# Weight buffers at four different offsets modulo 256 bytes, in a two-block transformer on one core

## The diff under test

The raw, high and low buffers become four tiles each. The tiles of slots 0, 1, 2 and 3 begin at 0, 96, 192 and 224 modulo 256, the raw, high and low parts alike. The activations stay at multiples of 256 bytes, with the residual 512 bytes further on and the region of the other tiles 256 bytes lower. To make room, the rope table moves into that region, at a place that is free only in the second layer, and is loaded there before the copy of the residual to HBM, with a semaphore of its own.

```diff
-        raw = at("w_raw", [P, 4, GK, C], 0)
-        whi = at("w_hi", [P, 4, GK, C], 32, F32R)
-        wlo = at("w_lo", [P, 4, GK, C], 0, F32R)
-        x = at("x_res", [P, TT, D], 64)
-        pos = [80.0]
+        LO_AT = [0 + 0 / K, 8 + 96 / K, 16 + 192 / K, 24 + 224 / K]
+        HI_AT = [32 + 256 / K, 40 + 352 / K, 48 + 448 / K, 56 + 480 / K]
+        raw = [at(f"w_raw{j}", [P, GK, C], LO_AT[j]) for j in range(4)]
+        whi = [at(f"w_hi{j}", [P, GK, C], HI_AT[j], F32R) for j in range(4)]
+        wlo = [at(f"w_lo{j}", [P, GK, C], LO_AT[j], F32R) for j in range(4)]
+        X_AT = 64.5
+        x = at("x_res", [P, TT, D], X_AT)
+        pos = [X_AT + 16]
...
-        rope = small("rope_tab", [P, 2, 3, 32])
...
-        U = 87.5
+        U = 87.25
...
-        X0 = 64 - U
+        X0 = X_AT - U
...
+        rope = u("rope_tab", [P, 2, 3, 32], 17)
...
-            fetch("small", rope[:], a["rope"])
...
+            fetch("rope", rope[:], a["rope"])
 
             pool.dma_start(a["x_dram"], x[:]).then_inc(sem("x_saved"), 16)
...
-                sc.activation(whi[:, s % 4], raw[:, s % 4], ACT.Copy).then_inc(hi_made, 1)
+                sc.activation(whi[s % 4][:], raw[s % 4][:], ACT.Copy).then_inc(hi_made, 1)
...
+            dve.wait_ge(sem("ld_rope"), 16)
             dve.wait_ge(sem("kr"), 1)
...
                         ins = three(b[:, t], xT[0][:, k, t * P:(t + 1) * P], xT[1][:, k, t * P:(t + 1) * P],
-                                    whi[:, s, q], wlo[:, s, q], k == 0, k == KD - 1)
+                                    whi[s][:, q], wlo[s][:, q], k == 0, k == KD - 1)
```

More of the change, by code:

```diff
@@ L317, in load @@
             def load(slot, src):
-                sp.dma_start(raw[:, slot].rearrange("p k c -> p (k c)"), src).then_inc(raw_in[slot], 16)
+                sp.dma_start(raw[slot][:].rearrange("p k c -> p (k c)"), src).then_inc(raw_in[slot], 16)
             def row(t, g):
@@ L827, in _ @@
                 hi_round(R1[f"sgu{r}"], y3T[0][:, 0, 2 * r:2 * r + 2].rearrange("p a b -> p (a b)"))
-            act.wait_ge(sem("ld_small"), 64)
+            act.wait_ge(sem("ld_small"), 48)
             to(21)
@@ L1128, in split @@
                 dve.wait_ge(hi_made, m.n + 1)
-                v.tensor_tensor(wlo[:, s % 4], raw[:, s % 4], whi[:, s % 4].bitcast(F32), ALU.subtract).then_inc(lo_made, 1)
+                v.tensor_tensor(wlo[s % 4][:], raw[s % 4][:], whi[s % 4][:].bitcast(F32), ALU.subtract).then_inc(lo_made, 1)
                 m.add()
@@ L1255, in _ @@
             dve.wait_ge(sem("ld_mcol"), 16)
-            dve.wait_ge(sem("ld_small"), 64)
+            dve.wait_ge(sem("ld_small"), 48)
             dve.wait_ge(sem("ld_sgug"), 16)
@@ L1814, in rows_chunk @@
                             ins = three(b[:, t], xT[0][:, k0 + k + q, c0:c0 + P], xT[1][:, k0 + k + q, c0:c0 + P],
-                                        whi[:, s, q], wlo[:, s, q], k + q == 0, k + q == kt - 1)
+                                        whi[s][:, q], wlo[s][:, q], k + q == 0, k + q == kt - 1)
                     if meta is not None:
@@ L1830, in cols_chunk @@
                             k = g * GK + q
-                            ins = three(b[:, f], whi[:, s, q, f * P:(f + 1) * P], wlo[:, s, q, f * P:(f + 1) * P],
+                            ins = three(b[:, f], whi[s][:, q, f * P:(f + 1) * P], wlo[s][:, q, f * P:(f + 1) * P],
                                         xT[0][:, k], xT[1][:, k], k == 0 and f % 2 == 0, k == KD - 1, True)
@@ L1867, in mods @@
                             k = g * GK + q
-                            ins = mm(ms[n][:], cond[:, k:k + 1].to_broadcast([P, P]), raw[:, g, q], start=k == 0, stop=k == KD - 1)
+                            ins = mm(ms[n][:], cond[:, k:k + 1].to_broadcast([P, P]), raw[g][:, q], start=k == 0, stop=k == KD - 1)
                         ins.then_inc(ada_used, 1)
@@ L2135, in _ @@
                             k = g * GK + q
-                            ins = three(banks[f], whi[:, s, q, f * P:(f + 1) * P], wlo[:, s, q, f * P:(f + 1) * P],
+                            ins = three(banks[f], whi[s][:, q, f * P:(f + 1) * P], wlo[s][:, q, f * P:(f + 1) * P],
                                         nT[0][:, k], nT[1][:, k], k == 0, k == KD - 1)
@@ L2159, in q_nope @@
                     for q in range(GK):
-                        ins = three(acc[0][:, 0, h * S:(h + 1) * S], whi[:, s, q, h * P:(h + 1) * P], wlo[:, s, q, h * P:(h + 1) * P],
+                        ins = three(acc[0][:, 0, h * S:(h + 1) * S], whi[s][:, q, h * P:(h + 1) * P], wlo[s][:, q, h * P:(h + 1) * P],
                                     qlT[0][:, q], qlT[1][:, q], q == 0, q == GK - 1)
@@ L2171, in q_rope @@
                         c0 = (2 + r) * P
-                        ins = three(acc[0][:, 1, r * S:(r + 1) * S], whi[:, s, q, c0:c0 + P], wlo[:, s, q, c0:c0 + P],
+                        ins = three(acc[0][:, 1, r * S:(r + 1) * S], whi[s][:, q, c0:c0 + P], wlo[s][:, q, c0:c0 + P],
                                     qlT[0][:, q], qlT[1][:, q], q == 0, q == GK - 1)
@@ L2181, in k_nope @@
                     for q in range(GK):
-                        ins = three(acc[1][:, h, 0:L], whi[:, s, q, h * P:(h + 1) * P], wlo[:, s, q, h * P:(h + 1) * P],
+                        ins = three(acc[1][:, h, 0:L], whi[s][:, q, h * P:(h + 1) * P], wlo[s][:, q, h * P:(h + 1) * P],
                                     kvT[0][:, q], kvT[1][:, q], q == 0, q == GK - 1)
@@ L2192, in v_rows @@
                         ins = three(acc[0][:, 0, t * S:(t + 1) * S], kvT[0][:, q, c0:c0 + P], kvT[1][:, q, c0:c0 + P],
-                                    whi[:, s, q, 2 * P:4 * P], wlo[:, s, q, 2 * P:4 * P], q == 0, q == GK - 1)
+                                    whi[s][:, q, 2 * P:4 * P], wlo[s][:, q, 2 * P:4 * P], q == 0, q == GK - 1)
                 ins.then_inc(sem("v_full"), 1)
```

## The program it belongs to

```python
p = h @ w_in + b_in                       # 2048 -> 6*512 + 3*2048
merged @ w_out                            # 2048 -> 2048
z = h @ w_up                              # 2048 -> 11264, then a convolution of 3 taps
(gelu(gate) * val) @ w_down               # 5632 -> 2048
...
z = n @ w_in_2                            # 16 meta positions + 256, 2048 -> 6208
q, kv = q_lat @ w_q_up, kv_lat @ w_kv_up  # then attention with rope
mixed @ w_out_2
(silu(m @ w_ffn_gate) * (m @ w_ffn_up)) @ w_ffn_down
```

## The kernel as it stood

| what | before |
|---|---|
| time, median of 3 runs | 3223.31 us (3222.3 to 3223.57) |
| the profiled execution | 3222.92 us, span 3221.1 us, mean granted clock 0.97 |
| TensorE matmul busy | 3063.3 us, 95% |
| VectorE, ScalarE busy | 1804.5 us (56%), 1271.6 us (39%) |
| chain that ended last | TensorE 90%, VectorE 5%, DMA 2%, ScalarE 1% |
| weight load to landing, 1 MB | 4.8 us (median of 484) |
| matmuls of 256 columns on h2T (weights stationary) | 3 x 2816 = 8448 |
| matmuls of 512 columns on hid, h1T, mgT, attT, ysT, mxT, y3T (weights move) | 3 x 1888 = 5664 |
| matmuls of 512 columns on nT | 3 x 320 = 960 |
| conversion to the high part, ScalarE | 1913 ns mean |
| subtraction for the low part, VectorE | 2303 ns mean |

### Profiler output for the unedited kernel

How to read it: one execution, slowest core, us unless ns; L and a number is a source line. 1 busy time by engine, 2 the same in 40 slices (tenths; PEclk the granted TensorE clock), 3 DMA queues, 4 the chain that set the end, 5 groups by cost and what they waited for, 6 DMA issues and landing times.

```text
span 3221.1 us, 43193 instructions
## 1 busy us (share of the span) xinstructions
PE 3063.3 (95%) x18045; PEld 2649.4 (82%) x18045; DVE 1804.5 (56%) x1704; ACT 1271.6 (39%) x1155; POOL 322.9 (10%) x460
## 2 busy tenths in 40 slices
PE   8899999996999999999698999989998999999998
PEld 3588777875999999888586888867777999999886
DVE  1476777786676766444545446654544444444444
ACT  0134554333444444343333333434433444444333
POOL 1000000001000000000106826610000000000000
PEclk9899999998999999999798999989998999999999
DMA  9776777893666655655345652226643455445554
GB/s 359 267 286 261 285 274 289 308 370 132 234 229 219 234 196 184 223 208 208 132 167 184 213 179 75 86 79 249 216 167 130 182 182 182 182 182 196 209 209 168
DMA packets 110498, 671.55 MB, mean 208 GB/s; under 512 B 23520, under 2 KB 25696, under 8 KB 33312
## 3 DMA queue, kind: packets, MB, share of 16 engines
q1 hardware_dynamic: 101584, 626.96, 53.4%
q0 software_dynamic: 8800, 42.97, 3.5%
HBM read 652.48 MB, written 17.40 MB: 208 GB/s over the span
## 4 chain that ended last, share of the span: by engine, by line
PE 90%; DVE 5%; DMA 2%; ACT 1%; issue 1%; SPq 0%; POOL 0%; DVEq 0%; POOLq 0%; ACTq 0%
PE acc L1798 27%; PE acc L1800 26%; PE acc L1799 26%; PE ms L1868 3%; PE tp L1843 2%; DVE w_lo L1129 1%; DMA w_raw<-w_stream 1%; DVE mod_sum L1204 1%; PE ms L2233 1%; PE acc L2262 0%; PE acc L2272 0%; DVE y L1170 0%; DMA ada<-ada_stream 0%; DMA w_raw<-ada_stream 0%; PE ms L2232 0%
## 5 line engine op out<-in xcount | busy, mean ns | idle before, releaser
L1129 DVE TENSOR_TENSOR w_lo<-w_raw,w_hi 128x2048 fp32r<-128x2048 f32 x484 | 1111.1, 2303 | 869.7 <-ACT w_hi L754 850.4
L754 ACT ACTIVATE w_hi<-w_raw 128x2048 fp32r<-128x2048 f32 x484 | 922.7, 1913 | 1084.9 <-DMA w_raw<-w_stream 1083.1
L1798 PE MATMUL acc<-h2T_hi,w_lo 128*128 128x256 f32 x2816 | 798.2, 283 | 3.4 <-DVE h2T_lo L1143 3.4
L1800 PE MATMUL acc<-h2T_hi,w_hi 128*128 128x256 f32 x2816 | 797.6, 283 | 0.0
L1799 PE MATMUL acc<-h2T_lo,w_hi 128*128 128x256 f32 x2816 | 797.5, 283 | 0.0
L1798 PEld LDWEIGHTS acc<-h2T_hi,w_lo 128*128 128x128 f32 x2816 | 541.4, 192 | 4.0 <-issue 4.0
L1799 PEld LDWEIGHTS acc<-h2T_lo,w_hi 128*128 128x128 f32 x2816 | 541.3, 192 | 0.0
L1800 PEld LDWEIGHTS acc<-h2T_hi,w_hi 128*128 128x128 f32 x2816 | 541.3, 192 | 0.0
L1798 PE MATMUL acc<-w_hi,hid_lo 128*128 128x512 f32 x704 | 275.0, 391 | 4.5 <-DVE w_lo L1129 4.5
L1799 PE MATMUL acc<-w_lo,hid_hi 128*128 128x512 f32 x704 | 274.6, 390 | 0.0
L1800 PE MATMUL acc<-w_hi,hid_hi 128*128 128x512 f32 x704 | 274.6, 390 | 0.0
(11 more groups left out here) (503 smaller groups left out, 3970.5 us busy)
## 6 DMA issues: line engine op xcount, KB each, us to landing
w_raw<-w_stream SPq DMA_DIRECT2D x484, 1024.0 KB, 4.8
ada<-ada_stream SPq DMA_DIRECT2D x64, 1024.0 KB, 6.9
w_raw<-ada_stream SPq DMA_DIRECT2D x32, 1024.0 KB, 6.1
g_dram<-gates_out SPq DMA_DIRECT2D x12, 512.0 KB, 7.1
gates_in<-g_dram POOLq DMA_DIRECT2D x12, 512.0 KB, 5.7
bias_rows<-b_in POOLq DMA_DIRECT2D x18, 256.0 KB, 6.1
x_res<-x POOLq DMA_DIRECT2D x2, 2048.0 KB, 13.1
g_dram<-gate_stage SPq DMA_DIRECT2D x8, 512.0 KB, 6.1
```

The lines of the kernel that those rows point to most:

```text
L754: sc.activation(whi[:, s % 4], raw[:, s % 4], ACT.Copy).then_inc(hi_made, 1)
L1129: v.tensor_tensor(wlo[:, s % 4], raw[:, s % 4], whi[:, s % 4].bitcast(F32), ALU.subtract).then_inc(lo_made, 1)
L1798: mm(o, sl, mh, start=start, stop=False, skip_group_check=share)
L1800: return mm(o, sh, mh, start=False, stop=stop, skip_group_check=share)
```

## Measured

About level: a run takes 0.32% more time than it did.

| | before | after |
|---|---|---|
| median | 3223.09 us (3215.04 to 3228.68, 16 runs) | 3234.14 us (3224.39 to 3238.96, 16 runs) |
| ratio | | 1.0032, 95% interval 1.0024 to 1.0039 |
| profiled execution, its span | 3222.92, 3221.1 us | 3228.6, 3226.8 us |
| mean granted clock | 0.970 | 0.971 |
| TensorE matmul busy, share of the chain | 3063.3 us, 90% | 3069.6 us, 90% |

What follows compares the result with a forecast made beforehand. TensorE was taken to bound the kernel. +21 us for 512-column and -4 us for 256-column matmuls, about half taken as +9 us, gave 3232 us, between 3190 and 3275 us.

Steps and rivals of the forecast that it cites:

- TensorE sets the end and only its matmuls can change: Whole kernel: TensorE is 95% busy and carries 90% of the chain of waits; no matmul, transfer or conversion added or removed.
- the rope table's new load costs nothing: Rope table's load: moves to a place where the vector engine waits long for other things, and adds nothing.
- the 13 ns of a matmul that are not streaming columns: First up stage: 119.8 ns per 256-column matmul less 106.9 leaves about 13 ns, the only part the weights' place can affect.
- The 512-column term: 5664 matmuls of 512 columns, three of four slots shifted, 5 ns each as where nT is stationary: +21 us.
- The 256-column term: 8448 matmuls of 256 columns, three of four slots shifted, -0.7 ns each as where nT moves: -4 us.
- about half of the sum was taken: Both matmul terms together: swapped stationary and moving roles make the carry-over from nT uncertain, so about half, +9 us.
- The way to a faster kernel: Shifted slots gain 2 ns on all 14112 matmuls, read from moving nT's blocks: 21 us lower, 3202 us; faster 0.32.

## Review

### Why the prediction was right, and which terms were not

The main cause: a matmul of 512 columns takes 6 to 7 ns longer when its weights and its activations begin at different places modulo 256 (down stages 226.7 ns from start to start before, 232.9 to 233.8 in the three shifted slots), and three slots of four were shifted. A matmul of 256 columns gets 2.3 ns shorter (120.0 to a mean of 117.7), which gives part of it back. With all offsets set back to 0, and everything else of the change kept, the kernel took 3224.4 us against 3224.6 before (ratio 0.9992 to 1.0012); with all four slots at 96 it took 3241.7 us.

The sum by measured terms: down stages 1584 shifted matmuls x 6.6 ns = 10.5 us; first input product 1296 x 5.5 (227.8 to 233.3) = 7.1; the other 512-column products on aligned activations 1368 x 6.2 = 8.5; together +26 us. Up stages 6336 x -2.3 = -14.6; the query products of the heads, less than 1 us. That is +11 us, in the measured 8 to 13.

The forecast of 3232 us lies 2 us from the measured 3234, by the mechanism that was named: dearer 512-column matmuls, cheaper 256-column ones, nothing else. That it lies so near is luck, as the terms show:

- That TensorE sets the end and only its matmuls can change: right. Load (4.8 us) and both conversions (1913 and 2304 ns) stayed as they were.
- That the rope table's new load costs nothing: right; it is issued 27 us before the first use, and the run with offsets 0 and the new load was not slower.
- That only the 13 ns of a matmul that are not streaming columns can depend on the place of the weights: not borne out. The 13 ns came from the difference of 512 and 256 columns, 106.9 ns. The same working in the shifted slots gives 233.3 - 117.7 = 115.6 ns for 256 columns and leaves 2 ns. So the shift changed what a further column costs, and not a fixed part alone.
- The 512-column term, 5 ns a matmul or +21 us, read from one tile whose blocks of 1088 bytes had shifted it against the weights all along: right in kind, too small; it measured +26 us.
- The 256-column term, -0.7 ns or -4 us: right in sign, much too small; it measured -2.3 ns and -15 us. The sign was luck too. The -0.7 ns compared a mean over that tile's blocks (272 columns) with a 256-column matmul plus 16 columns. Block by block, in the trace of the kernel before, the one that begins at 0 as the weights do took 124.8 ns, and those at 64, 128 and 192 took 125.9, 127.0 and 127.0: in that tile the shifted blocks were the dearer ones.
- Then about half of the sum was taken, because moving and stationary roles were swapped between that tile and the change. The reason did not hold for the loss: with the 512-column matmuls done as two of 256 on the same stationary activations, weights still moving, no shifted slot was dearer (119.8 ns in the first slot, 119.9, 113.6 and 118.2 in the others). The sum before halving, +17 us, was too high because the second term was too small by 10 us, the first only by 5, and the halving brought it to +9, near the measured 11: errors that cancelled.
- The way to a faster kernel, 2 ns gained on all 14112 matmuls, was read from a block that took 0.37 us where the next three took 0.38 each. The faster block is the one at 0, so the row showed what a shift costs, not what it gains. A gain exists, but in the short form; the long form lost nearly three times as much.

What the two accesses are that get into each other's way is not shown, nor that it is two accesses. In the 200 us of the up stage that were counted, the engine's matmul and weight-load rows are both busy for all 200 us: a matmul streams one operand while weights are loaded. The Trainium skill, "TensorE: Matmul & The Clock Gate", section "Step-by-step: what each phase is for", says that TensorE has two independent read ports and that loading the next weights takes no read bandwidth from the running matmul. If that meant that the weights' place does not matter, the offset would change nothing and the kernel stay at 3223 us; the distances of 226.7 against 233.3 ns at one clock, and the 11 us, do not agree with it. With the high and low parts shifted apart, a matmul's time followed neither its own two operands alone nor its moving operand and the next weights alone. The kernel before shows the same in the tile with 1088-byte blocks: as stationary operand of 512 columns, the slices that agree with the weights took 231.0 ns among shifted neighbours, and not 226.7.

### What to carry to other kernels

Compare the distances of matmul starts, not their recorded durations, and give the slots of a ring different offsets: one trace then holds the aligned case and the shifted ones beside each other. Leave out stretches of low clock: six distances of 320 ns at a clock of 0.50 raised the mean of the 384-column matmuls from 174.8 to 177.2 ns in one slot, which turns the sign of a 1 ns effect. In this kernel 512-column fp32r matmuls want weights and activations at the same place modulo 256, and 256-column ones gain at most of the differences tried, so one offset for all stages is a compromise whose sign follows the mix of the two forms. A term carried over from a look-alike should be carried by what the two share in form, here the number of columns, and read part by part: the average over that tile's blocks hid that its aligned block was the fast one.

### What was not expected of the hardware

- The cost of one matmul depends on where its operands begin relative to each other modulo 256, at a clock of 1.00. For 512 columns: 226.7 ns where they agree and 232 to 234 with the weights 96, 128, 160, 192 and 224 past the activations. For 256 columns with the weights stationary: 120.0 where they agree and at 160, 118.7 at 128, 117.4 to 117.8 at 96, 192 and 224; with the weights moving, 119.8 where they agree, 119.9 at 96, 113.6 at 192, 118.2 at 224.
- The sign turns between 256 and 512 columns: 256 took 2.3 ns less when shifted, 512 took 6.6 ns more. With 384 columns, among 128-column ones, it was 1.0 ns more, too little to place the turn. Why is open.
- 128-column matmuls with weights of their own started 112 ns apart, hardly less than the 120 ns of 256 columns. What bounds them was not isolated.
